# A causal mask moved from matmuls on the scores to one VectorE minimum on the probabilities

**Profile.** How to read it: one execution, slowest core, us unless ns; L and a number is a source line. 1 busy time by engine, 2 the same in 40 slices (tenths; PEclk the granted TensorE clock), 3 DMA queues, 4 the chain that set the end, 5 groups by cost and what they waited for, 6 DMA issues and landing times.

```text
span 3055.3 us, 42942 instructions; the slowest of 8 cores (3040.8 to 3055.3 us)
## 1 busy us (share of the span) xinstructions
PE 2889.6 (95%) x13840; PEld 1247.5 (41%) x13840; DVE 1127.7 (37%) x1832; ACT 1487.1 (49%) x2483; POOL 180.2 (6%) x322
## 2 busy tenths in 40 slices
PE   3999899999999979999999999999999999999997
PEld 1444344444444434444343343344334333433343
DVE  4322443443443344344343243234224322521343
ACT  3202142423423454545546645665774777588631
POOL 1010211111110000000000000000000000000000
PEclk9999899999999979999999999999999999999998
DMA  9473968667666334354363354235226322621253
GB/s 267 79 137 98 214 142 210 146 155 202 139 157 162 113 116 150 111 173 146 100 189 120 95 154 148 85 100 191 76 76 188 102 78 73 190 64 61 84 179 117
DMA packets 109317, 411.44 MB, mean 135 GB/s; under 512 B 14192, under 2 KB 14192, under 8 KB 102384
## 3 DMA queue, kind: packets, MB, share of 16 engines
q1 hardware_dynamic: 85968, 294.37, 31.1%
q0 software_dynamic: 23136, 114.33, 17.0%
HBM read 404.99 MB, written 72.37 MB: 156 GB/s over the span
## 4 chain that ended last, share of the span: by engine, by line
PE 84%; ACT 5%; DMA 4%; issue 4%; DVE 3%; SPq 0%; POOL 0%; DVEq 0%; ACTq 0%; POOLq 0%
PE pb L511 19%; PE pb L359 16%; PE pb L523 10%; PE pb L379 8%; PE pb L557 8%; PE pb L433 5%; PE pb L494 5%; PE pb L604 4%; PE pb L466 3%; PE pb L454 2%; PE pb L347 2%; ACT pt L779 1%; DMA wsl<-sin 1%; DMA xb<-xc 1%; DMA ada_late<-ada 1%
## 5 line engine op out<-in xcount | busy, mean ns | idle before, releaser
L779 ACT ACTIVATE pt<-pb,biasT 128x512 bf16<-128x512 f32 (+3 forms) x1152 | 684.4, 649 | 343.9 <-PE pb L433 226.0
L511 PE MATMUL pb<-hF,wsl 128*128 128x512 bf16 x2816 | 725.4, 380 | 7.9 <-DVE sg L1148 4.9
L511 PEld LDWEIGHTS pb<-hF,wsl 128*128 128x128 bf16 x2816 | 258.8, 98 | 326.5 <-issue 62.8
L721 ACT ACTIVATE sl<-pb 128x512 bf16<-128x512 f32 x176 | 104.5, 594 | 542.0 <-PE pb L359 541.8
L557 PE MATMUL pb<-pt,Vc 128*128 128x512 bf16 (+3 forms) x1152 | 331.9, 366 | 26.6 <-DVE osb L1174 13.8
L359 PE MATMUL pb<-hT,W1g 128*128 128x512 bf16 x1408 | 339.4, 383 | 11.0 <-ACT hT L697 6.3
L523 PE MATMUL pb<-actT,wsl 128*128 128x512 bf16 x1408 | 343.7, 379 | 0.3 <-DVE actT L1156 0.3
L359 PE MATMUL pb<-hT,W1u 128*128 128x512 bf16 x1408 | 336.7, 382 | 0.0
L1148 DVE SCALAR_TENSOR_TENSOR sg<-th,pb 128x512 bf16<-128x512 f32 x176 | 121.0, 688 | 546.7 <-ACT th L838 497.4
L379 PE MATMUL pb<-actT,wd 128*128 128x512 bf16 x1192 | 264.5, 382 | 6.6 <-DVE actT L990 6.6
L433 PE MATMUL pb<-qT,KT 64*128 64x512 bf16 (+3 forms) x1152 | 215.5, 370 | 28.8 <-ACT nt L765 21.9
(11 more groups left out here) (135 smaller groups left out, 2296.5 us busy)
## 6 DMA issues: line engine op xcount, KB each, us to landing
wsl<-sin SPq DMA_DIRECT2D x88, 512.0 KB, 5.1
wsl<-s2g SPq DMA_DIRECT2D x88, 512.0 KB, 3.7
wsl<-s2u SPq DMA_DIRECT2D x88, 512.0 KB, 3.6
ada_late<-ada POOLq DMA_DIRECT2D x96, 256.0 KB, 7.8
wsl<-s2d SPq DMA_DIRECT2D x64, 384.0 KB, 3.1
wsl<-s2d SPq DMA_DIRECT2D x64, 320.0 KB, 2.9
wd<-s1d SPq DMA_DIRECT2D x48, 384.0 KB, 20.0
wsl<-sout SPq DMA_DIRECT2D x32, 512.0 KB, 4.3
```

Source lines behind the costliest of these rows:

```text
L511: mm = e.matmul(ps[:], wv[:, kc, (fc % 2) * 128:(fc % 2 + 1) * 128], hF[:, kc, :], start=(kc == 0), stop=(kc == 7))
L779: e.activation(pt[(2 * s + half) % 6][:, n0:TB], ps[:, n0:TB], AF.Exp, bias=biasT[:, kb, h:h + 1], scale=0.125).then_inc(a_p, 1)
```

**Old kernel.**

| | before |
|---|---|
| three runs, all with the same kernel | 3058.43, 3079.27, 3532.15 us (median 3079.27) |
| profiled execution, slowest core, span | 3055.3 us |
| TensorE matmul busy | 2889.6 us (95%) |
| ScalarE busy | 1487.1 us (49%) |
| VectorE busy | 1127.7 us (37%) |
| chain that ended last | PE 84%, ACT 5%, DMA 4%, issue 4%, DVE 3% |

**Reference program.**

```python
s = einsum('bhqd,bhkd->bhqk', qb, kb) * scale
s = s + F[:, :, q0:q1, None] - F[:, :, None, :q1]
s = where(kpos[None, :] <= qpos[:, None], s, -inf)
p = softmax(s, axis=-1)
out = einsum('bhqk,bhkd->bhqd', p, vb)
```

**Patch.** The identity-times-mask matmuls that added -30000 above the diagonal of the scores are left out. The mask tile now holds 3e38 where a key may be seen and 0 elsewhere, and VectorE takes the minimum of it and the 128 x 128 diagonal square of both heads' `pt` tiles in one instruction, in place. The `pt` tiles become one tensor so that both heads' squares are one access. The value matmuls of a diagonal step wait for it on a new semaphore. The minimum of step s+1 is issued on VectorE in step s, ahead of the output copy and of the second group of FFN evictions; those of steps 0 and 1 stand in the convolution part.

```diff
@@ constants
-NEG = -30000.0
+BIG = 3.0e38
-        pt = [at(f"pt{k}", o_pt + 1024 * k, [128, TB], BF16) for k in range(6)]
+        pt = at("pt", o_pt, [128, 6, TB], BF16)
@@ tensor program
+        def masked_no(i, s):
+            pr, kb = pair_steps(i)[s]
+            return 16 * i + 4 * pr + kb - 4 * i + 1
@@ def qk(i, s):
                     mm = e.matmul(both[half][:, n0:TB], KT[b0:b0 + 64, pr, kb * 128:(kb + 1) * 128],
-                                  qT[b0:b0 + 64, pr, n0:TB], start=True, stop=(dq < 0))
-                    if dq < 0:
-                        close_group(mm, ("s", i, s, half))
-                if dq >= 0:
-                    for half in range(2):
-                        mm = e.matmul(both[half][:, n0:n0 + 128], ident_b[:], mask_b[:], start=False, stop=True)
-                        close_group(mm, ("s", i, s, half))
+                                  qT[b0:b0 + 64, pr, n0:TB], start=True, stop=True)
+                    close_group(mm, ("s", i, s, half))
@@ def pv(s):
+                        if kb >= 4 * i:
+                            pe.wait_ge(v_msk, masked_no(i, s))
                         pe.wait_ge(a_p, k + 1)
@@ vector program, convolution part of in_proj
                 for cc in range(4):
+                    if cc == 3:
+                        causal(i, 0)
...
+                causal(i, 1)
+            def causal(i, s):
+                pr, kb = pair_steps(i)[s]
+                if kb < 4 * i:
+                    return
+                n0 = (kb - 4 * i) * 128
+                k = 2 * s % 6
+                two = pt[:, k:k + 2, n0:n0 + 128]
+                dve.wait_ge(a_p, 2 * (step0(i) + s) + 2)
+                e.tensor_tensor(two, two, mask_b[:, None, :].broadcast_to([128, 2, 128]), ALU.min).then_inc(v_msk, 1)
@@ def attention(i), vector program
                         gc_scale(i, s // nkb - 1)
+                    if 0 < s < len(steps) - 1:
+                        causal(i, s + 1)
                     if s % nkb == nkb - 1:
                         po_copy(i, s // nkb)
                     ffn2_part((i, s, 1))
@@ gpsimd program
-            const(e.memset(mask_b[:], 0.0))
-            const(e.affine_select(mask_b[:], mask_b[:], [[1, 128]], ALU.is_ge, NEG,
+            const(e.memset(mask_b[:], BIG))
+            const(e.affine_select(mask_b[:], mask_b[:], [[1, 128]], ALU.is_ge, 0.0,
                                   base=0, channel_multiplier=-1))
```

More of the change, by code:

```diff
@@ L22 @@
 REST = 70
-N_CONST = 19
+N_CONST = 17
 IN_UNITS = [(0, 256), (256, 256), (512, 256), (768, 256), (1024, 256), (1280, 264),
@@ L178, in build_program @@
         tri_f = at("tri_f", room(512), [128, 128], F32)
-        ident_b = at("ident_b", room(256), [128, 128], BF16)
         mean_b = at("mean_b", room(256), [128, 128], BF16)
@@ L241, in build_program @@
         v_bias, v_po, v_out, v_f = sem("v_bias"), sem("v_po"), sem("v_out"), sem("v_f")
+        v_msk = sem("v_msk")
         G = Banks(pbanks)
@@ L554, in pv @@
                         pe.wait_ge(p_ones, 1)
+                        if kb >= 4 * i:
+                            pe.wait_ge(v_msk, masked_no(i, s))
                         pe.wait_ge(a_p, k + 1)
                         c0 = 2 * half
-                        mm = e.matmul(po[:, n0:TB], Vc[:, kb, pr, c0:c0 + 128], pt[(2 * s + half) % 6][:, n0:TB],
+                        mm = e.matmul(po[:, n0:TB], Vc[:, kb, pr, c0:c0 + 128], pt[:, (2 * s + half) % 6, n0:TB],
                                       start=(kb == 0), stop=(kb == nkb - 1))
@@ L778, in exps @@
                     ps = group(("s", i, s, half))
-                    e.activation(pt[(2 * s + half) % 6][:, n0:TB], ps[:, n0:TB], AF.Exp, bias=biasT[:, kb, h:h + 1],
+                    e.activation(pt[:, (2 * s + half) % 6, n0:TB], ps[:, n0:TB], AF.Exp, bias=biasT[:, kb, h:h + 1],
                                  scale=0.125).then_inc(a_p, 1)
@@ L1389, in gpsimd_program @@
                                   base=0, channel_multiplier=-1))
-            const(e.memset(ident_b[:], 0.0))
-            const(e.affine_select(ident_b[:], ident_b[:], [[-1, 128]], ALU.not_equal, 1.0,
-                                  base=0, channel_multiplier=1))
             const(e.memset(blk_b[:], 0.0))
```

**Outcome.** The kernel needs nearly the same time, 0.47% more.

The changed kernel takes 1.0047 times the time of the kernel before, 95% interval 1.0024 to 1.0070, so 14 us more (7 to 21). Run again beside the experiments it took 1.0057 (1.0004 to 1.0109). The forecast was 11 us less. In some runs of every kernel the cores of one die or of both showed a lower granted clock and took longer, and those runs are left out of all comparisons.

The account below looks back on a forecast made before the run. The prediction took TensorE to bound the kernel around attention. Removing mask matmuls saves 17 us, minus 3 for blocks 5 to 7 and 3 for block 0: 11 us less, 3056 us predicted, range 3040 to 3080.

Parts of the forecast that it names:

- 17 us for the matmuls: Mask matmuls of the diagonal steps: 128 pairs at 0.13 us of TensorE issue removed, almost all on the path, 17 us less.
- 6 for the minimum: Cost of the minimums in the attention: 3 us in blocks 5 to 7 and 3 us in block 0.
- TensorE bounds these stages: Around attention, TensorE is busy 1763 of 1840 us, VectorE only 664, so removed mask matmuls shorten the path.
- The minimum's length: One VectorE minimum of 256 elements a row: estimated 0.2 to 0.45 us, 26 to 58 us for all 128.
- the minimum fits between the exponentials and the value matmuls in block 4: Diagonal step of block 4: lasts some 2 us, exponentials of 256 columns take 0.84 us, so the minimum fits.
- Blocks 5 to 7 at 3 us: 48 diagonal steps there: value matmuls after the 128-column tile may wait 0.1 us for the minimum, 3 us together.
- Block 0 at 3 us: Block 0, without FFN work to fill: minimum queues ahead of the output copy that value matmuls await, 3 us.
- The strongest way to slower: VectorE, waiting for exponentials, holds back FFN evictions: 77 us less 17, near 3120 us; slower by over 2%: 0.04.

**Why the prediction was wrong.**

The main cause of the outcome: the 128 minimums cost more than the mask matmuls they replace, and most of that cost comes from their place in VectorE's in-order queue. In the attention stages (from a block's first value matmul to its first output-projection matmul, summed over the blocks, good to some 2 us), leaving the mask matmuls out gave 13.5 us (shown by the kernel that has neither matmuls nor minimum), and the minimum took 20.6 us; 14.6 of these came back when the same minimums were only moved in VectorE's order. 20.6 - 13.5 is the 7.1 us by which the stages grew. In blocks 0 to 5 alone, where the measurement is good to some tenths, the four figures are 9.7, 17.5, 12.9 and 7.8. The prediction had put 17 us for the matmuls and 6 for the minimum.

- **TensorE bounds these stages, and the mask matmuls lie on its path: right.** Without them and without a minimum the kernel took 0.9944 of the time before.
- **The term of 17 us for the matmuls, 128 pairs at 0.13 us: somewhat too large in the stages.** Measured 13.5 us there; the whole time, 17 us less (5 to 29), does not tell the two apart. In blocks 1 to 5, 16 pairs gave 1.6 to 1.8 us, 0.10 to 0.11 us a pair; in block 0, where TensorE waits for other engines anyway, they gave 1.0 in all.
- **The minimum's length, estimated at 0.2 to 0.45 us: right.** It took 291 ns. The Trainium skill, "VectorE: DVE Perf Modes", section "The TRN2 errata — SBUF-src ops pay a fixed extra latency per instruction", gives (N + 151)/0.96 ns for a float32 tensor_tensor add of N elements a row, and its section "The perf-mode tier table (the rule you actually need)" has a bf16 tensor_tensor in SBUF at twice the float32 rate. An estimate from the two, with 256 elements counted as 128, is (128 + 151)/0.96 = 291 ns, and it agrees with this trace.
- **The step that failed: that the minimum fits between the exponentials and the value matmuls in block 4, and so costs nothing in blocks 1 to 4.** The prediction compared the 2 us that a diagonal step lasts with the exponentials, 0.84 us, plus a minimum, and took the minimum to start when the exponentials end. It did not ask here what stands ahead of it in VectorE's queue. In one such step of the changed kernel the minimum stood behind a gate eviction of the FFN, which waits for a tanh that ScalarE does after the exponentials; it started 1.2 us after its operands were complete, and TensorE waited 0.88 us. Blocks 1 to 4 were given no cost and paid 5.2, 0.5, 1.4 and 2.6 us. With the minimum moved to the head of its step, blocks 2 to 5 took to 0.1 us what they take with no minimum at all: there the longer chain of two exponentials and a minimum does fit. In the step of 256 columns that the prediction had looked at, the minimum fitted in the changed kernel too (exponentials until 1902.58, minimum at 1902.68, no wait); the stalls stand in other steps of the same block. The order that did the harm was in the trace of the kernel before. In the step of block 4 that later stalled, the eviction (L1148), behind which the minimum was then issued, runs until 2017.87, after the value matmuls have started (core 3, in order of time: start, length):

```profile
2015.32 1.27 ACT L779 ACTIVATE pt<-pb,biasT 128x512 bf16<-128x512 f32 x2 [1.05 <-PE pb L439]
2016.48 0.60 ACT L838 ACTIVATE th<-pb 128x512 f32<-128x512 f32 x1
2017.18 0.69 DVE L1148 SCALAR_TENSOR_TENSOR sg<-th,pb 128x512 bf16<-128x512 f32 x1 [4.37 <-ACT th L838]
2017.33 0.59 PE L557 MATMUL pb<-pt,Vc 128*128 128x512 bf16 x2
```

- **Blocks 5 to 7 at 3 us, for waits of up to 0.1 us in 48 steps (which makes up to 4.8): the size near, the wait another.** Block 5 paid 1.4 us, and blocks 6 and 7 together 3.1 (good to 2 us). Three stalls of 1.0 to 1.1 us behind the gate eviction in block 7 make up most of the new waits that the trace shows there, not the 0.1 us that the prediction read from the last tile. That the sum comes near is luck.
- **Block 0 at 3 us, for a minimum ahead of the output copy: half of it.** It paid 6.4. The prediction looked at the output copy between head pairs. The largest stall was at the start: the minimum of step 1 stood behind the last convolution, which waits for ScalarE, and the value matmuls waited 3.68 us.
- **The strongest way to slower, FFN evictions held back behind the minimum for 77 us: the right queue and the wrong direction.** With minimums that wait the same way but that no matmul waits for, blocks 1 to 5 lost 0.0 us; only block 0 lost 2.9, through its output copy. In blocks 1 to 5 the loss was the minimum held back behind the evictions and the scaling.

What stays open: the timed difference of the slowest core (14 us, 7 to 21) is larger than the 7.1 us in the attentions, though the interval reaches down to it. The median of a run's eight cores gives 7.5 us over before in the first 14 runs, but 13 us in the five of the repetition. In one profiled execution of the changed kernel the first FFN, whose instructions are unchanged, took 10 us more in the median over the cores, at a lower granted clock (0.969 against 0.991), in another 1 us more (0.974). There four cores of eight, and two in the other, took 1059 to 1065 us at clocks of 0.947 to 0.965. The change is not needed for it, since two cores of the kernel with neither matmuls nor minimum took 1061 and 1065 us at 0.949 and 0.964. No run shows why the clock was lower. The 4.0 us that block 0 still pays, against the kernel without a minimum, in the best order tried, and the 0.6 us in block 1 and 1.4 us in blocks 6 and 7, were not separated further.

**What to carry to other kernels.**

When work is moved to an engine with idle time, write down its place in that engine's order and, for each instruction ahead of it, what that one waits for: an idle engine whose queue head waits for work that a third engine does later is not free. Here 37 us of minimums on an engine that was 37% busy cost 20.6 us, and a change of order alone gave 14.6 of them back. And the best place differs by stage: the head of the step was right where TensorE had FFN work to fill the gap, and wrong in block 0, where the output copy behind it was what TensorE waited for (44.0 us with the minimum first in the step, 41.7 as changed, 36.3 before).

**What the runs showed that was not expected.**

In block 0's attention, where TensorE waits for the other engines, its granted clock fell as well. On one core it was 0.68 before and 0.53 after the change, as TensorE's matmul count there fell from 102 to 73 and the waits grew. The kernel with neither mask matmuls nor minimum, with 74, had 0.65 on the same core, so most of the fall came with the waits and not with the missing matmuls. With every minimum put at its better place in VectorE's order it was 0.58 in 39.26 us (length, then busy time of PE, PEld, DVE, ACT, POOL, granted clock, DMA share, GB/s):

```profile
1106.60:1145.86 39.26, 19.66 (x73) 5.77 (x72) 17.59 (x35) 24.39 (x51) 4.76 (x5) 0.58 0.15 52
```

The clock has two levels, 1.2 and 2.4 GHz, and 0.53 means that nearly the whole stage ran at the lower; in order of time a 512-column matmul then takes 0.43 us instead of 0.22 from one start to the next (in the kernel before, on core 5, three of them start at 1103.06, 1103.49 and 1103.92). How much of block 0's 5.4 us is clock was not separated, and the cores of one kernel give no single rate: with minimums that no matmul waits for, the clock there lay between 0.59 and 0.67 and the time stayed at 38.1 to 38.3 us; in the changed kernel it was 0.57 on the cores with 40.9 to 41.2 us and 0.53 to 0.54 on those with 41.7 to 41.9.

And the attention of a block with FFN work to fill repeats in blocks 1 to 5 over cores and runs to 0.1 us, while whole times of one kernel spread over more than 20 us: differences of some tenths of a per cent between the kernels, which the whole times left undecided, were read from the stages of one profile each.
